# A decoder trunk whose cached values, kept halves and second norm are placed anew

## What was changed

1. The 32 matmuls of the samples' cached values, one block between gate banks 9 and 10, are dealt as four groups of eight ahead of the half banks of gate banks 10 and 11.
2. The last two kept halves of branch B (6 and 7) are loaded into free room by SyncE and added by VectorE, and no longer by accumulating DMAs; the loads of x for the residual move to later steps, and one weight sum of w_out is started behind the kept halves.
3. In the second norm GpSimd sums the squares of the first half of the tokens and VectorE those of the second; each merges its two rows, so that TensorE sums one row instead of two. The reciprocal root goes through DRAM and comes back broadcast by DMA, in place of TensorE's nine spreading matmuls, PSUM and three copies. The first two finishes of w_up move from steps 4 and 5 to 6 and 7.
4. Of the first loads, the keys' and values' weights come after the fifth block of tokens, and not after all; the keys and values of the blocks start one block earlier, and two splits of weights move by a bank or two.

```diff
+        FIN_UP = {6: (0,), 7: (1,), 10: (2,), 11: (3,), 12: (4,), 13: (5, 6)}
+
-            return [(g - 1, 7)] * (w == 0 and g > 0) + [(g, m) for m in FIN.get(w, ())]
+            return [(g - 1, 7)] * (w == 0 and g > 0) + [(g, m) for m in (FIN_UP if g == G_UP else FIN).get(w, ())]
+
+        def square_at(m):
+
+            return c_half(h_t, {1: 6, 2: 7, 3: 6, 5: 7, 6: 6, 7: 7}[m])
...
                 sp.dma_start(x_stage[:, t, :], x_prompt[0, t * P:(t + 1) * P, :]).then_inc(x_in[t], 16)
+                if t == 4:
+                    for half, col in ((0, OK), (1, OVA)):
+                        sp.dma_start(kv_raw[:, :, half * HD:(half + 1) * HD],
+                                     w_in[:, col:col + HD].rearrange("(k p) n -> p k n", p=P)).then_inc(kv_in, 16)
             sp.dma_start(x_stage[0:NB, NBLK, :], x_sample[:, 0, :]).then_inc(x_in[NBLK], 16)
...
                           for half, col in ((0, OK), (1, OVA))]
-                if g == 0:
-                    for col, src in halves:
-                        sp.dma_start(kv_raw[:, :, col:col + HD], src).then_inc(kv_in, 16)
-                else:
+                if g > 0:
                     load(j, s, [(raw[:, s, :, col:col + HD], src) for col, src in halves])
...
                         bring(g, xn, xn_keep, ((1, 0), (0, 0), (0, 1), (1, 1))[w - 9], xn_in)
-                    if g == G_OA and w in (9, 10, 11, 12):
-                        bring(g, res, x_keep, ((0, 0), (0, 1), (1, 0), (1, 1))[w - 9], res_in)
+                    if g == G_OA and w == 9:
+                        bring(g, res, x_keep, (0, 0), res_in)
+                    if g == G_OA and w == 6:
+                        sp.wait_ge(h_kept[3], 2 * 16)
+                        for m in (6, 7):
+                            sp.wait_ge(*dve_done(G_OA, m - 6))
+                            sp.dma_start(c_half(gate, m - 6), keep_half(h_keep, m)).then_inc(hk_in[m - 6], 16)
+                    if g == G_OUT and w in (2, 4, 6):
+                        sp.wait_ge(wp_split, 14 * g + w)
+                        bring(G_OA, res, x_keep, {2: (0, 1), 4: (1, 1), 6: (1, 0)}[w], res_in)
                     if w == 12 and g + 1 < NM:
...
                                      sq_v[0:NB, KT - 2:KT, HT:HT + D // 2]).then_inc(vs_stored, 16)
+                    if g == G_UP and w == 3:
+                        sp.wait_ge(rs_ready, 1)
+                        with nc.allow_non_contiguous_dma(reason="one number of each token, 4 KB"):
+                            sp.dma_start(rs_keep[0, 0:SEQ].rearrange("(t p) -> p t", p=P), rstd[:, 0:NBLK]).then_inc(rs_kept, 16)
+                            sp.dma_start(rs_keep[0, SEQ:T].rearrange("(p a) -> p a", a=1), rstd[0:NB, NBLK:NTOK]).then_inc(rs_kept, 16)
+                        sp.wait_ge(rs_kept, 32)
+                        sp.dma_start(rstd_b[:, :], rs_keep.to_broadcast([P, T])).then_inc(rb_in, 16)
                     if w == 3:
...
                 pool.wait_ge(sq_ready, m + 1)
-                th = C_ORDER[m // 2][1]
-                acc = sq_acc[:, :, th * HT:(th + 1) * HT]
-                nc.gpsimd.tensor_tensor(acc, acc, sq_tmp[:, :, :], ALU.add).then_inc(sq_added, 1)
+                if m > 1:
+                    pool.wait_ge(sq_added, m - 1)
+                acc = sq_acc[:, :, 0:HT]
+                nc.gpsimd.tensor_tensor(acc, acc, square_at(m), ALU.add).then_inc(sq_added, 1)
...
                     add_s3(G_OUT)
-                    for m in range(4, 8):
+                    for m in range(4, 6):
                         add_h(m)
+                    add_s2(G_OUT)
                 if g == G_OUT:
-                    for m in (1, 2, 3, 5):
+                    for m in (1, 2, 3):
                         add_square(m)
+                    pool.wait_ge(sq_added, 3)
+                    nc.gpsimd.tensor_tensor(sq_acc[:, 0, 0:HT], sq_acc[:, 0, 0:HT], sq_acc[:, 1, 0:HT], ALU.add).then_inc(sq_added, 1)
                     add_s3(G_UP)
-                    add_square(6)
                     add_s2(G_UP)
-                    add_square(7)
                     pool.wait_ge(var_ready, 1)
...
                 bank_high(n)
-                if n in (2, 5):
-                    w_high(n // NT + 2)
+                if n == 1:
+                    w_high(2)
+            w_high(3)
             act.wait_ge(x_kept, 16)
...
                     act.wait_ge(*c_moved(g, m))
-                    act.wait_ge(*dve_done(G_OA, 7))
+                    act.wait_ge(h_summed, 2)
                     k0 = MH * C_ORDER[m // 2][0] + 2 * (m % 2)
...
                         scale_v(t)
-                for m in {(G_OUT, 11): (0, 1), (G_OUT, 12): (2, 3), (G_OUT, 13): (4, 5), (G_UP, 0): (6,), (G_UP, 1): (7,)}.get((g, w), ()):
+                for m in {(G_OUT, 11): (0, 1), (G_OUT, 12): (2, 3), (G_OUT, 13): (4,), (G_UP, 0): (5, 6), (G_UP, 1): (7,)}.get((g, w), ()):
                     square(m)
...
                     scale_x(t - 1)
+                if t == 5:
+                    split_lo(1, 1)
                 if t >= 2:
                     low(t - 2)
-                if t == 5:
-                    split_lo(1, 1)
             scale_x(NTOK - 1)
...
                 bank_low(n)
-                if n in (2, 5):
-                    split_lo(n // NT + 2, n // NT % 2)
+                if n == 1:
+                    split_lo(2, 0)
             dve.wait_ge(xn_kept[3], 2 * 16)
             mask(0)
+            split_lo(3, 1)
             bank_low(3 * NT - 1)
...
+            def add_square(m):
+
+                dve.wait_ge(sq_ready, m + 1)
+                if m > 5:
+                    dve.wait_ge(sq_summed, m - 5)
+                acc = sq_acc[:, :, HT:T]
+                tt(acc, acc, square_at(m), ALU.add).then_inc(sq_summed, 1)
+
                 dve.wait_ge(*c_moved(g, m))
+                dve.wait_ge(rb_in, 16)
                 c = c_half(c_of[g], m)
...
+
+            def add_kept(m):
+
+                dve.wait_ge(hk_in[m - 6], 16)
+                dve.wait_ge(*dve_done(G_OA, m))
+                c = c_half(h_t, m)
+                tt(c, c, c_half(gate, m - 6), ALU.add).then_inc(h_summed, 1)
...
                 elif g == G_OUT:
-                    dve.wait_ge(h_added[6 + n], 16)
+                    dve.wait_ge(h_summed, n + 1)
                 elif g == G_UP or g in down:
                     dve.wait_ge(mixed, NTOK)
+                elif g == G_OUT:
+                    dve.wait_ge(h_added[4 + n], 16)
                 dve.wait_ge(t_added, t_count(g, 1 + (2 * n if g == G_OUT else n)))
...
                     out_dve(h - 1)
+                if (g, w) == (G_UP, 2):
+                    add_square(7)
+                    dve.wait_ge(sq_summed, 3)
+                    tt(sq_acc[:, 0, HT:T], sq_acc[:, 0, HT:T], sq_acc[:, 1, HT:T], ALU.add).then_inc(sq_summed, 1)
                 if (g, w) == (G_V, 13):
                     w_low_piece(h + 1)
-                if (g, w) == (G_UP, 3):
-                    for n, (bank, t0, t1) in enumerate(RB):
-                        dve.wait_ge(rb_ready, n + 1)
-                        w_ = min(t1 * P, T) - t0 * P
-                        cp(rstd_b[:, t0 * P:t0 * P + w_], ps[:, bank, 0:w_]).then_inc(rb_moved, 1)
-                    dve.wait_ge(rb_moved, len(RB))
                 for e, m in finished(g, w):
...
                         finish_a(m)
+                if (g, w) in ((G_OA, 13), (G_OUT, 0)):
+                    add_kept(6 if g == G_OA else 7)
                 sums_of_x(g, w)
+                if g == G_UP and w in (0, 1):
+                    add_square(5 + w)
                 if (g, w) == (G_UP, 2):
...
                     spread(t - 2)
-                for e in {5: (0,), 6: (1, 2), 7: (3,), 8: (4,)}.get(t, ()):
+                for e in {4: (0,), 5: (1, 2), 6: (3,), 7: (4,), 8: (5,)}.get(t, ()):
                     keys_values(e)
             spread(NTOK - 2)
-            keys_values(5)
             pe.wait_ge(xt_moved, 8)
             pe.wait_ge(xt_moved_v, 8)
+            keys_values(6)
             bank(1, 4, 1, 1, ready=6, ks=range(KT // 2))
             spread(NTOK - 1)
-            keys_values(6)
-            bank(1, 4, 1, 1, ks=range(KT // 2, KT))
             keys_values(7)
             keys_values(8)
+            bank(1, 4, 1, 1, ks=range(KT // 2, KT))
             pe.wait_ge(xt_moved, NTOK)
...
             pe.wait_ge(cv_in, 16)
-            for b in range(NB):
-                for g in range(NG):
-                    c = b * H + g * HPG
-                    last = mm(ps[0:HD, 6, c:c + HPG], cv[:, b, g * HD:(g + 1) * HD], dp_t[:, b, g * HPG:(g + 1) * HPG],
-                              start=True, stop=True)
-            last.then_inc(dpv_done, 1)
+            def cache_values(samples):
+                for b in samples:
+                    for g in range(NG):
+                        c = b * H + g * HPG
+                        last = mm(ps[0:HD, 6, c:c + HPG], cv[:, b, g * HD:(g + 1) * HD], dp_t[:, b, g * HPG:(g + 1) * HPG],
```

(60 more changed lines are left out.)

## What the kernel has to compute

```python
def merge_and_ffn(x, a, b, ga, gb, w_oa, w_ob, w_out, ln2_g, w_up, w_down):
    h = jax.nn.sigmoid(ga) * (a @ w_oa) + jax.nn.sigmoid(gb) * (b @ w_ob)
    x = x + h @ w_out
    xn = rmsnorm(x, ln2_g)
    return x + jnp.square(jax.nn.relu(xn @ w_up)) @ w_down

# xn = rmsnorm(x, ln1_g);  u, v, q, k, va, ga, gb = split(xn @ w_in)
# branch A: a = u * (tril(W_s) @ rmsnorm(v) + b), in chunks of 128 positions
# branch B: sliding-window attention, 16 query heads on 4 key heads, window 128;
#           the 8 sample tokens attend to 128 cached keys and values each
# y = rmsnorm(merge_and_ffn(...))
# also put out: the key and value windows and the normalised v rows of the samples
```

## Where the time went without the edit

| | |
|---|---|
| time, median of 3 runs | 1558.52 us (1554.1 to 1558.84) |
| the profiled execution's own time | 1558.26 us |
| its span | 1556.5 us |
| TensorE matmul busy | 1532.4 us (98%), 12,254 instructions |
| VectorE busy | 1075.3 us (69%) |
| ScalarE busy | 764.2 us (49%) |
| GpSimd busy | 198.7 us (13%) |
| mean granted TensorE clock | 0.994 of full speed |
| share of PE in the chain that ended last | 92% |

### Profiler output for the unedited kernel

The page is one execution under the profiler, slowest core; times in us unless marked ns, Lnnn a source line. Parts: engine busy times, 40 slices in busy tenths (PEclk is TensorE's granted clock), DMA queues, the critical chain, the costliest instruction groups (busy, mean ns, idle before and its releaser), DMA issues.

```text
span 1556.5 us, 28886 instructions
## 1 busy us (share of the span) xinstructions
PE 1532.4 (98%) x12254; PEld 1502.3 (97%) x12254; DVE 1075.3 (69%) x1441; ACT 764.2 (49%) x1153; POOL 198.7 (13%) x199
## 2 busy tenths in 40 slices
PE   7999999999999999999999999999999999999998
PEld 7998989999999999999999999999999999999997
DVE  7566664314687686857677676977697769776975
ACT  6565565414546645565533745434543454345533
POOL 7132232100001310000020310000000000000001
PEclk9999999999999999999999999999999999999999
DMA  9521011317695344545595355455454545454612
GB/s 249 191 61 35 28 30 30 95 43 186 184 309 149 108 108 128 136 119 140 148 264 142 117 115 163 109 147 125 136 136 136 136 121 145 115 142 120 156 32 110
DMA packets 108296, 200.13 MB, mean 129 GB/s; under 512 B 18624, under 2 KB 46272, under 8 KB 100840
## 3 DMA queue, kind: packets, MB, share of 16 engines
q1 hardware_dynamic: 90264, 127.15, 24.5%
q0 software_dynamic: 10384, 64.00, 21.1%
q10 hardware_dynamic: 7520, 7.14, 1.4%
HBM read 121.28 MB, written 19.30 MB: 90 GB/s over the span
## 4 chain that ended last, share of the span: by engine, by line
PE 92%; DVE 3%; issue 2%; ACT 1%; DMA 1%; POOL 0%; SPq 0%; ACTq 0%; DVEq 0%; POOLq 0%
PE ps L1730 69%; PE ps L1478 13%; PE ps L1466 3%; PE ps L1565 2%; PE ps L1547 2%; PE ps L1504 1%; PE ps L1708 1%; DVE y_t L1455 1%; DMA wbuf<-wbuf 1%; DVE wp_lo L1238 0%; DVE xp_lo L1244 0%; ACT wp_hi L747 0%; DMA x_stage<-in_x_prompt 0%; DVE k_lo L1102 0%; PE ps L1652 0%
## 5 line engine op out<-in xcount | busy, mean ns | idle before, releaser
L1730 PE MATMUL ps<-xp_hi,wp_hi 128*128 128x258 f32 x3136 | 888.5, 283 | 4.8 <-DVE wp_lo L1238 3.5
L1730 PE MATMUL ps<-xp_lo,wp_hi 128*128 128x258 f32 x3136 | 890.5, 284 | 0.0
L1730 PE MATMUL ps<-xp_hi,wp_lo 128*128 128x258 f32 x3136 | 884.4, 282 | 0.0
L1730 PEld LDWEIGHTS ps<-xp_hi,wp_hi 128*128 128x128 f32 x3136 | 595.3, 190 | 6.8 <-DVE wp_lo L1238 4.2
L1730 PEld LDWEIGHTS ps<-xp_hi,wp_lo 128*128 128x128 f32 x3136 | 595.0, 190 | 0.0
L1730 PEld LDWEIGHTS ps<-xp_lo,wp_hi 128*128 128x128 f32 x3136 | 592.9, 189 | 0.0
L747 ACT ACTIVATE wp_hi<-wbuf 128x1024 fp32r<-128x1024 f32 x196 | 207.7, 1060 | 529.7 <-PE ps L1730 522.9
L1238 DVE TENSOR_TENSOR wp_lo<-wbuf,wp_hi 128x1024 fp32r<-128x1024 f32 x196 | 247.2, 1261 | 159.4 <-ACT wp_hi L747 159.4
L1478 PE MATMUL ps<-xn_hi,w_hi 128*128 128x344 f32 x456 | 151.8, 333 | 0.9 <-DVE q_st L1105 0.9
L1478 PE MATMUL ps<-xn_lo,w_hi 128*128 128x344 f32 x456 | 146.6, 322 | 0.0
L1478 PE MATMUL ps<-xn_hi,w_lo 128*128 128x344 f32 x456 | 146.6, 321 | 0.0
(11 more groups left out here) (205 smaller groups left out, 1598.7 us busy)
## 6 DMA issues: line engine op xcount, KB each, us to landing
wbuf<-wbuf POOLq DMA_DIRECT2D x57, 1024.0 KB, 7.6
wbuf<-in_w_up SPq DMA_DIRECT2D x24, 1024.0 KB, 5.4
wbuf<-in_w_down SPq DMA_DIRECT2D x24, 1024.0 KB, 5.0
wbuf<-in_w_in SPq DMA_DIRECT2D x18, 1024.0 KB, 5.5
raw<-in_w_in SPq DMA_DIRECT2D x38, 256.0 KB, 3.3
wbuf<-in_w_ob SPq DMA_DIRECT2D x6, 1024.0 KB, 7.3
wbuf<-in_w_oa SPq DMA_DIRECT2D x6, 1024.0 KB, 5.0
wbuf<-in_w_out SPq DMA_DIRECT2D x6, 1024.0 KB, 11.0
```

The source lines that it names most:

```text
L1730: last = mm(ps[:, 2 * p + b, 0:HN], w[:, (2 * n + p // 2) % 2, k, p % 2 * P:(p % 2 + 1) * P], x[n % 2][:, k, b * HN:(b + 1) * HN], start=( ...
```

## Expected

TensorE, busy 98% of the span, was taken to bound the kernel. The terms 3 + 1.9 + 1.2 + 3.6 + 2.5 - 2 summed to 10.2 us, giving 1548.5 us, between 1543 and 1555.5.

## Timing with the edit

The changed kernel took 1537.53 us (median, 1537.17 to 1538.36) beside 1557.54 us for the kernel before.

A forecast was written before the change was run, and what follows sets the result against it.

The forecast's parts named there:

- The cached values: Gate banks: dealing the burst of 64 short passes between half banks should leave the clock up, counted as 3 us.
- The sums of the second norm: Second norm: half of the 36 passes goes, 1.9 us, and the half-length burst spares 1.2 us of clock loss.
- The spreading of the reciprocal root: Second norm, behind the sums: the spreading matmuls and their waits all go, 3.6 us.
- The charge for VectorE: Second norm: VectorE gets three additions of squares and a merge while TensorE waits on its splits; 2 us charged.
- The hole in w_out: Where the last kept halves come back: TensorE's 3.7 us hole is for h; 2.5 us return with VectorE adding.
- The start: First loads and first keys and values: gains or loses under 1 us.
- The way to end slower: SyncE's wait for the reciprocal root delays weights' loads; TensorE stalls over 15 us, time 1564 us; slower has 0.04.

## Looking back

### Why the prediction was wrong

The measured outcome, 20 us less, has its main cause in TensorE alone: at four places it no longer waits, repeats small work or runs at half its clock. By the traces it gained 8.8 us in the second norm, 6.0 us in w_out, 4.4 us among the first tokens and 2.1 us at the cached values. About a third of that is the clock: before, 17.1 us ran at 1.2 GHz, which cost about 7 us (2.2 at the cached values, about 1.5 in w_out, 1.6 in the second norm and 1.6 among the first tokens); after, none did until the very end. The sum was forecast at 10.2 us, and 21.3 us came in the traces. The direction was right. Too low were the second norm by 4.1 us (4.7 forecast with the charge for VectorE, 8.8 measured), the start by over 3.4 and w_out by 3.5; the cached values were too high by 0.9.

- The cached values. The forecast counted 3 us for a clock that stays up when the 64 short passes are dealt between half banks. In a kernel with the burst put back (and the first loads' order as well, 1543.82 us in all), the clock was at 1.2 GHz for 6.8 us from within the burst on, and 2.2 us were lost there. The mechanism was right, the size a little high; the short passes inside the slow stretch lose less than the clock's share (64 took 4.8 us as a burst that was partly at 1.2 GHz, and 4.1 us dealt), and cutting banks in halves costs about 0.5 us.
- The sums of the second norm. Forecast 1.9 us for half the passes and 1.2 us for the clock behind them; with the nine sums made twice the kernel took 1541.34 us and it was 1.8 and 1.5 us, with the clock at 0.63 over the 4.6 us behind them, as before the change. Right.
- The spreading of the reciprocal root. Forecast 3.6 us; with TensorE's nine matmuls put back the kernel took 1541.25 us, and 3.3 us more in its trace. Right. The broadcast through DRAM landed 3.2 us ahead of its first use.
- The charge for VectorE. This step failed: 2 us were charged for the squares that it took over, as delays of the splits that TensorE waits for. Before, VectorE was busy for 12.00 of 12 us from 889 to 901 us and TensorE for 11.62. In the changed kernel TensorE is busy for 20.00 of 20 us at that place, though VectorE is busy for 18.07 of them, and about 1.1 us that TensorE had lost on late splits, up to the sums, came back. The additions were counted at about 4 us, but over the whole span VectorE's busy time did not grow (1075.3 to 1074.2 us). The term that the forecast lacked is read from the traces: in the kernel before, five operations of VectorE that otherwise take 1.2 us took 1.9 to 4.0 us, each beside one of GpSimd's additions of squares and ending 1.1 us after it, 8.4 us more than their usual time in all; with half of the squares on VectorE, two are left that are long (1.9 and 3.5 us, 2.9 us more in all). No run undid the squares or the later finishes of w_up alone, so how the 1.1 us divides between them stays open.
- The hole in w_out. Forecast 2.5 us of it back; 6.0 us came in the trace: 4.0 us in the hole (3.7 of them idle) and 2.0 us behind it, where the clock had been at 1.2 GHz (the same piece lost 0.5 us at full clock in the kernel with both parts undone, so about 1.5 are the clock's, which the forecast left out). The step that failed is the cause of the hole: it was put down to h, with VectorE as the limit of what could come back. Half of it was another thing, the sum of w_out's weights. A load of one of its quarters was issued at 789.5 us in the kernel before and landed only at 815.0, 25 us later, with the residual's loads of x and the accumulating DMAs of h in flight; in the changed kernel it took 13.5 us. With the last two kept halves added by DMAs again, or with the residual's loads early again, no piece lost over 0.1 us (1538.23 and 1537.97 us beside 1537.53); with both, 4.6 us were lost in the trace (1542.91 us). The weights' sum landed at 808.8 us in the changed kernel, at 812.4 with either part undone and at 816.9 with both, and by an estimate from these traces TensorE could use it at no cost until about 812.7.
- The start. This step failed: it was put at under 1 us without a reason, and measured 4.4 us. With the first weights' loads and the order of keys and values put back (in the kernel of 1543.82 us), 4.3 us of it were lost. Read from the chains, it is 1.8 us of keys' and values' matmuls of one block that now run in an idle time near 14 us, about 1.6 us by a stretch of 3.4 us at 1.2 GHz that followed that idle time, and 0.9 us of a wait for a split of q near 52 us. The trace of before showed all three, and the forecast named none of them.
- The way to end slower. SyncE's wait for the reciprocal root was to delay the weights' loads and stall TensorE for over 15 us. It delayed nothing: the only DMA that TensorE waited for in the changed kernel is the first tokens' load.

What is not settled by a run: 8.8 us less 3.3 and 3.3 leaves 2.2 us of the second norm. Set beside each other, the two traces give 1.1 us on late splits, 0.4 us idle ahead of the sums, 2.1 us for the burst (3.88 to 1.81 us), 1.6 us for the clock behind it and 3.4 us for the spreading with its waits, 8.6 us together. The first two of these were undone in no run. That the half clock in w_out of before was set off by the hole's idle time is argued only from its place, since it did not come back with the same idle times.

The Trainium skill, page TensorE: Matmul & The Clock Gate, Part 1, calls 1.2 GHz the state of an idle TensorE and 2.4 GHz that of a busy one. The stretch near 17 us, which began behind 2.1 us of idle time, agrees. The bursts differ: TensorE was busy for 3.60 of 3.60 us in 36 passes with one column each, and the clock fell behind them. The measurement decides: here the clock fell behind work without a gap.

The same skill's page DMA: Bandwidth & Descriptors, section Queues, rings and completion order, says that each DMA engine takes turns between the queues that have work for it. The landing of w_out's quarter is in line with it only in part. The accumulating DMAs go by another queue than the loads: added on top of the residual's early loads, they made the landing 25.2 us instead of 20.8, but without those loads it stayed at 13.5 us. The step from 13.5 to 20.8 us is due to loads in the same queue.

### What to carry to other kernels

Where one engine is 98% busy, look in its busy time for stretches at a low granted clock and at what came right before each: the two bursts of short matmuls in this kernel cost twice, once by themselves and once by the clock behind them. Dealing one between half banks and halving the other took both costs away or down.

Where two streams of DMAs delay a third, undoing one of them may cost nothing while undoing both costs all. Compare the landing with the time at which it is needed, and read the slack, before saying that a part of a change does nothing.

Before charging an engine for work that it takes over from another, look whether the other's work beside it lengthens its own operations.

Work that has its inputs early belongs into idle times that are there in any case: one block's keys and values, moved 4 us ahead, brought their own 1.8 us and about 1.6 us of clock.

### What the runs showed of the hardware

- The granted clock fell behind short matmuls with no idle time at all: 36 passes with one column in 3.6 us, and 64 passes with four columns in 4.8 us. It stayed up with 18 passes in 1.8 us, and with 16 passes in 1.0 us between half banks of 2.1 us.
- Idle times of 1.9 and 1.6 us in two neighbouring block products were followed by 3.4 us at 1.2 GHz in the kernel before, and by none in the kernel that had nearly the same idle times (2.0 and 1.6 us) with everything else changed. Where the clock falls is not told by the idle times alone.
- A row of 1,032 single numbers went from SBUF to DRAM within 8.3 us of its issue, as the broadcast load that waits for it was issued then (894.0 to 902.3 us), and the broadcast to 128 partitions landed 6.0 us after its issue.
- While GpSimd added squares (128x1032 float32 numbers in SBUF, 2.4 to 3.5 us for each addition), operations of VectorE with both operands in SBUF took 1.9 to 4.0 us and not 1.2 us, and ended 1.1 us after GpSimd's. Those that read PSUM kept their 0.7 us.
- One load of 1 MB took 13.5, 20.8 or 25.2 us from issue to landing, as other loads and accumulating DMAs were in flight beside it.
